# Hybrid encoder block on one core: projections from x as transposed in memory, the norm's roots applied to their results

**Profiler page.** How to read it: one execution, slowest core, us unless ns; L and a number is a source line. 1 busy time by engine, 2 the same in 40 slices (tenths; PEclk the granted TensorE clock), 3 DMA queues, 4 the chain that set the end, 5 groups by cost and what they waited for, 6 DMA issues and landing times.

```text
span 1293.2 us, 18580 instructions
## 1 busy us (share of the span) xinstructions
PE 1272.9 (98%) x6202; PEld 1022.0 (79%) x6202; DVE 998.6 (77%) x1507; ACT 769.5 (60%) x1154; POOL 148.3 (11%) x175
## 2 busy tenths in 40 slices
PE   7999999999999999999999999999999999999998
PEld 7999998866667666687678888888888888888886
DVE  6677569778888876676879887787878887887856
ACT  6487648577676875633445565646474565656470
POOL 3000036400000001322300001000010000000010
PEclk9999999999999999999999999999999999999999
DMA  6111200000000014200143746576574846575667
GB/s 222 34 54 41 74 1 1 1 2 9 9 10 9 10 48 165 91 9 23 62 136 87 175 109 159 126 169 134 146 170 94 191 97 170 110 170 133 164 140 250
DMA packets 40939, 123.02 MB, mean 95 GB/s; under 512 B 7378, under 2 KB 8082, under 8 KB 34484
## 3 DMA queue, kind: packets, MB, share of 16 engines
q0 software_dynamic: 7200, 52.43, 21.4%
q1 hardware_dynamic: 33684, 69.86, 15.5%
HBM read 62.34 MB, written 59.80 MB: 94 GB/s over the span
## 4 chain that ended last, share of the span: by engine, by line
PE 85%; DVE 7%; ACT 4%; issue 2%; DMA 1%; SPq 0%; POOL 0%; DVEq 0%; ACTq 0%
PE banks L2967 31%; PE banks L3039 15%; PE banks L100 7%; PE banks L102 7%; PE banks L101 7%; PE banks L1954 2%; PE banks L2060 2%; PE banks L2104 2%; PE banks L2107 2%; PE banks L2061 2%; PE banks L2105 2%; PE banks L2062 2%; ACT e_f L1567 1%; PE banks L1909 1%; PE banks L1933 1%
## 5 line engine op out<-in xcount | busy, mean ns | idle before, releaser
L2967 PE MATMUL banks<-x_hi,slot_h 128*128 128x512 f32 x616 | 242.9, 394 | 2.9 <-DVE slot_l L2653 1.4
L2967 PE MATMUL banks<-x_lo,slot_h 128*128 128x512 f32 x616 | 243.5, 395 | 0.0
L2967 PE MATMUL banks<-x_hi,slot_l 128*128 128x512 f32 x616 | 242.9, 394 | 0.0
L2435 ACT ACTIVATE slot_h<-up_raw 128x512 fp32r<-128x512 f32 x127 | 79.9, 630 | 174.5 <-PE banks L2967 170.2
L2967 PEld LDWEIGHTS banks<-x_hi,slot_h 128*128 128x128 f32 x616 | 115.6, 188 | 31.6 <-DVE slot_l L2653 2.2
L2967 PEld LDWEIGHTS banks<-x_lo,slot_h 128*128 128x128 f32 x616 | 115.6, 188 | 27.0
L2967 PEld LDWEIGHTS banks<-x_hi,slot_l 128*128 128x128 f32 x616 | 115.7, 188 | 26.9
L2513 ACT ACTIVATE staged<-banks 128x1024 f32<-128x1024 f32 x100 | 101.6, 1027 | 40.9 <-PE banks L3039 40.9
L3039 PE MATMUL banks<-dn_h,a_h 128*128 128x512 f32 x280 | 110.4, 394 | 0.0
L2418 POOL DMA_DIRECT2D down_sums<-staged x50 | 44.2, 885 | 571.0 <-ACT staged L2513 496.0
L3039 PE MATMUL banks<-dn_h,a_l 128*128 128x512 f32 x280 | 109.6, 391 | 0.0
(11 more groups left out here) (357 smaller groups left out, 2870.8 us busy)
## 6 DMA issues: line engine op xcount, KB each, us to landing
down_sums<-staged POOLq DMA_DIRECT2D x50, 1024.0 KB, 8.0
up_raw<-in_w_up SPq DMA_DIRECT2D x88, 256.0 KB, 3.7
dn_raw<-in_w_down SPq DMA_DIRECT2D x22, 512.0 KB, 6.7
win_raw<-in_w_in SPq DMA_DIRECT2D x11, 512.0 KB, 3.3
x_tm<-in_x_tm SPq DMA_DIRECT2D x8, 512.0 KB, 5.9
wo_raw<-in_w_out SPq DMA_DIRECT2D x16, 256.0 KB, 4.0
h<-in_x_tm SPq DMA_DIRECT2D x8, 512.0 KB, 5.7
down_sums<-h SPq DMA_DIRECT2D x3, 1024.0 KB, 6.6
```

What stands on the lines that cost most here:

```text
L2435: nc.scalar.activation(s_h[slot], x, ACT.Copy).then_inc(sem["up_hi"], 1)
L2967: ins = nc.tensor.matmul(o, s[slot][:, k], xs[w], start=fresh and k == 0 and n == 0, stop=k == 3 and n == 2, skip_group_check=not fresh)
```

**Old kernel.**

| | before |
|---|---|
| median of three | 1294.04 us |
| profiled execution, its own time | 1295.26 us |
| span of the profile | 1293.2 us |
| TensorE busy | 1272.9 us (98%) |
| VectorE busy | 998.6 us (77%) |
| ScalarE busy | 769.5 us (60%) |
| GpSimd busy | 148.3 us (11%) |
| share of TensorE in the chain that ended last | 85% |
| of VectorE | 7% |

**Computes.**

```
h = concat(meta_tokens, x)                       # 16 + 1024 tokens, 1024 wide
hn = h * rsqrt(mean(h * h) + 1e-6) * norm_mix_g
x_lru, g_lru, c_q, c_kv, k_pe = split(hn @ w_in) # 512, 512, 256, 128, 32 columns
xc = dwconv(x_lru)                               # 4 taps along the tokens
y_lru = rg_lru_bidir(xc) * gelu(g_lru)           # gates from xc, one scan in each direction
q = rmsnorm(c_q) @ w_uq ;  kv = rmsnorm(c_kv) @ w_ukv
... heads normed, rotary, dense attention over 1040 tokens -> y_mla
h = h + concat(rmsnorm(y_lru), rmsnorm(y_mla)) @ w_out
h = h + (silu(dwconv(rmsnorm(h) @ w_gate)) * (rmsnorm(h) @ w_up)) @ w_down
out = h without the 16 meta tokens
```

**Patch.** x also comes transposed from memory (`x_raw0` in two halves of the features for the first 272 tokens, `x_raw` for the others), is split without being scaled, and is projected. The gain of the norm is multiplied into the weights (tile 1 on VectorE, the others on GpSimd). x with the token on the partition is still loaded, for the sums of squares alone. Their reciprocal roots, set on the diagonals of eight matrices of 128x128 (and one of 16x16), are spread over all partitions by nine TensorE products against ones (units "R"), and ScalarE copies them to a row tile `x_rb`. VectorE, not ScalarE, now reads the x and g units, multiplying by `x_rb`; the gelu then runs over a whole tile in SBUF. The epsilons of the latent norms are multiplied by the variance, since c stays unscaled. The R units stand behind the first unit of tile x1. Only lines with work in them are shown; the old token loads, scalings, transposes and ScalarE reads that go are mostly cut.

```diff
     later_units.insert(later_units.index(("g", 1, 0)) + 1, ("st", 0, 0))
-    units = first_units + later_units
+    r_units = units_of("R", 0)
+    units = first_units + later_units[0:1] + r_units + later_units[1:]
...
+    AT = 7
+    ST_BANK = (AT + shared) % 8
     rest = [u for u in later_units[shared:] if u[0] != "st"]
-    bank_no = [n % 4 for n in range(len(first_units))] + [(4 + n) % 8 for n in range(shared)] +\
+    bank_no = list(range(len(first_units))) + [AT, 1, 3, 5] + [(AT + n) % 8 for n in range(1, shared)] +\
               [ST_BANK if u[0] == "st" else (ST_BANK + 1 + rest.index(u) % 7) % 8 for u in later_units[shared:]]
...
-    act_reads = [u for u in units if u[0] in "xGkg"]
-    dve_reads = [u for u in units if u[0] in ("c", "st")]
+    act_reads = [u for u in units if u[0] in "RGk"]
+    dve_reads = [u for u in first_units if u[0] == "c"] + [u for u in first_units if u[0] == "x"] +\
+                [u for t in (("x", 1), ("x", 2), ("c", 1), ("x", 3), ("c", 2), ("g", 0), ("st", 0), ("g", 1), ("g", 2), ("g", 3))
+                 for u in units_of(*t)]
...
         sp.dma_start(par, dram["par"]).then_inc(sem["par_in"], 16)
         sp.dma_start(ident, dram["ident"]).then_inc(sem["ident_in"], 16)
-        load_x(0)
-        load_x(1)
-        sp.dma_start(mix_g, dram["mix_g"].unsqueeze(0).broadcast_to([P, D])).then_inc(sem["mix_g_in"], 16)
         load_w(0)
-        load_x(2)
+        load_raw_0(0)
         load_w(1)
-        load_x(3)
-        load_x(4)
+        load_raw_0(1)
+        load_raw(1)
+        load_raw(2)
+        load_raw(3)
+        load_tm(0)
+        sp.dma_start(x_meta, dram["meta_tm"]).then_inc(sem["x_meta_in"], 16)
+        load_tm(1)
+        load_tm(2)
+        load_w(2)
+        load_tm(3)
         load_gw(0)
-        load_w(2)
-        for j in range(5, NL):
-            load_x(j)
...
+        def gain_w(n):
+            cols = ROPE if tiles[n][0] == "k" else P
+            pool.wait_ge(sem["w_in"][n % 3], 16 * (n // 3 + 1))
+            w = w_raw[n % 3][:, :, 0:cols]
+            nc.gpsimd.tensor_tensor(w, w, mix_g.unsqueeze(2).broadcast_to((P, KD, cols)), ALU.mult).then_inc(sem["w_gain"], 1)
+
+        pool.wait_ge(sem["par_in"], 16)
+        gain_w(0)
         softplus()
+        pool.wait_ge(sem["w_gain"], 2)
+        for n in range(2, len(tiles)):
+            gain_w(n)
...
+            act.wait_ge(sem["w_gain"], n + 1)
...
+            x, i = x_of(j)[0:n], x_col(j)
+            nc.scalar.activation(x, x, ACT.Square, accum_out=x_var[0:n, i:i + 1]).then_inc(sem["x_sq"], 1)
...
+        def std_x():
+            act.wait_ge(sem["x_var"], 2)
+            for n, ts in PARTS:
+                nc.scalar.activation(x_std[0:n, ts], x_var[0:n, ts], ACT.Sqrt).then_inc(sem["x_std"], 1)
...
+        def high_x(c, w):
+            c0, cn = LOAD_CH[c]
+            act.wait_ge(sem["xt_in"][3] if c else sem["xr_in"][w], 16)
+            nc.scalar.activation(xn_h[:, HALVES[w], c0:c0 + cn], x_raw[c][:, HALVES[w]], ACT.Copy).then_inc(sem["x_hi"], 1)
...
+        def copy_r():
+            for c, (c0, cn) in enumerate(((META, 4 * P), (META + 4 * P, 4 * P), (0, META))):
+                wait_unit(act, ("R", 0, c))
+                nc.scalar.activation(x_rb[:, c0:c0 + cn], ps(("R", 0, c))[:, 0:cn], ACT.Copy).then_inc(sem["read_act"], 1)
...
         def gelu(f):
-            if f:
-                act.wait_ge(sem["y_lru"], f)
-            for c, (c0, cn) in enumerate(CH):
-                wait_unit(act, ("g", f, c))
-                nc.scalar.activation(gel[:, c0:c0 + cn], ps(("g", f, c))[:, 0:cn], ACT.Gelu_apprx_tanh)\
-                  .then_inc(sem["read_act"], 1)
+            wait_read(act, ("g", f, 2))
+            nc.scalar.activation(gel, gel, ACT.Gelu_apprx_tanh).then_inc(sem["gelu"], 1)
...
+        act.wait_ge(sem["lam_e"], 1)
+        nc.scalar.activation(x_std[:, 0:1], con["lam_t"][:, 1, 0:1], ACT.Sqrt)
+
+        high_x(0, 0)
+        high_w(0)
+        high_x(0, 1)
+        high_w(1)
+        high_x(1, 0)
+        high_x(1, 1)
+        read_c(0, 0)
+        square_x(1)
+        square_x(2)
         square_x(0)
...
         square_x(4)
-        std_x(4)
...
         read_c(0, 1)
-        for c in range(2, len(LOAD_CH)):
-            read_x(0, c)
-            read_c(0, c)
+        for j in range(5, NL):
+            square_x(j)
+        std_x()
+        read_c(0, 2)
+        high_w(2)
+        high_gw(0)
+        read_c(0, 3)
+        copy_r()
...
+        def gain_w(n):
+            dve.wait_ge(sem["w_gain"], n)
+            dve.wait_ge(sem["w_in"][n % 3], 16 * (n // 3 + 1))
+            nc.vector.tensor_tensor(w_raw[n % 3], w_raw[n % 3], mix_g.unsqueeze(2).broadcast_to((P, KD, P)), ALU.mult)\
+              .then_inc(sem["w_gain"], 1)
...
+        def high_low_x(c):
+            c0, cn = LOAD_CH[c]
+            dve.wait_ge(sem["xr_in"][c - 2], 32)
+            for w in range(2):
+                link(nc.vector.tensor_copy(xn_h[:, HALVES[w], c0:c0 + cn], x_raw[c][:, HALVES[w]]))
+                low_part(c, w)
...
+        def low_part(c, w):
+            c0, cn = LOAD_CH[c]
+            nc.vector.tensor_tensor(xn_l[:, HALVES[w], c0:c0 + cn], x_raw[c][:, HALVES[w]],
+                                    f32(xn_h[:, HALVES[w], c0:c0 + cn]), ALU.subtract).then_inc(sem["x_lo"], 1)
...
+        def var_x():
+            dve.wait_ge(sem["x_sq"], NL)
+            for n, ts in PARTS:
+                nc.vector.tensor_scalar(x_var[0:n, ts], x_var[0:n, ts], 1.0 / D, EPS, ALU.mult, ALU.add)\
+                  .then_inc(sem["x_var"], 1)
+
+        def diag_x():
+            dve.wait_ge(sem["x_std"], 2)
+            for n, ts in PARTS:
+                link(nc.vector.reciprocal(x_r[0:n, ts], x_std[0:n, ts]))
+            dve.wait_ge(sem["ident_in"], 16)
+            nc.vector.tensor_tensor(x_dg, ident.unsqueeze(1).broadcast_to((P, XT, P)),
+                                    x_r[:, 0:XT].unsqueeze(2).broadcast_to((P, XT, P)), ALU.mult).then_inc(sem["x_dg"], 1)
+            nc.vector.tensor_scalar(x_dgm, ident[0:META, 0:META], x_r[0:META, XT:NT], None, ALU.mult)\
+              .then_inc(sem["x_dg"], 1)
+            dve.wait_ge(sem["x_var"], 2)
+            for n, ts in PARTS:
+                link(nc.vector.tensor_scalar(v_kv_eps[0:n, ts], x_var[0:n, ts], EPS, None, ALU.mult))
+                link(nc.vector.tensor_scalar(v_q_eps[0:n, ts], x_var[0:n, ts], EPS * EPS, None, ALU.mult))
...
+        def read_scaled(u, out):
+
+            c0, cn = chunk(u)
+            wait_unit(dve, u)
+            nc.vector.tensor_tensor(out, ps(u)[:, 0:cn], x_rb[:, c0:c0 + cn], ALU.mult).then_inc(sem["read_dve"], 1)
+
+        def read_x(f):
+            if f == 0:
+                dve.wait_ge(sem["set_up"], 3)
+                wait_read(dve, ("R", 0, 2))
+            else:
+                dve.wait_ge(sem["conv"], f)
+            for u in units_of("x", f):
+                c0, cn = chunk(u)
+                read_scaled(u, xpad[:, 2 + c0:2 + c0 + cn])
+
+        def read_g(f):
+            if f:
+                dve.wait_ge(sem["y_lru"], f)
+            for u in units_of("g", f):
+                c0, cn = chunk(u)
+                read_scaled(u, gel[:, c0:c0 + cn])
...
                 if d == 0:
                     nc.vector.tensor_tensor_scan(yl[:, f, :], A[0], X[0], 0.0, ALU.mult, ALU.add)\
                       .then_inc(sem["scanned"], 1)
+                    if f + 2 < LF:
+                        read_x(f + 2)
...
         def gate_out(f):
             dve.wait_ge(sem["lru_sum"], f + 1)
-            wait_read(dve, ("g", f, 2))
+            dve.wait_ge(sem["gelu"], f + 1)
...
         softplus_first()
-        var_x(0)
-        var_x(1)
-        scale_x(0)
-        scale_x(1)
+        low_x(0, 0)
         low_w(0)
...
+        gain_w(1)
+        low_x(0, 1)
         low_w(1)
...
+        low_x(1, 0)
+        low_x(1, 1)
+        high_low_x(2)
+        high_low_x(3)
+        low_c(0, 0)
+        low_c(0, 1)
+        var_x()
+        diag_x()
+        low_c(0, 2)
+        low_w(2)
+        low_gw(0)
+        low_c(0, 3)
+        read_x(0)
         conv(0)
         low_xc(0)
         low_w(3)
+        read_x(1)
         conv(1)
         low_w(4)
...
         low_w(9)
+        read_g(0)
+        low_w(10)
         gate_out(0)
-        low_w(10)
...
-        gate_out(1)
+        read_g(1)
         dve.wait_ge(sem["ukv_hi"], 1)
         nc.vector.tensor_tensor(ukv_l, ukv_raw, f32(ukv_h), ALU.subtract).then_inc(sem["ukv_lo"], 1)
+        gate_out(1)
+        read_g(2)
         gate_out(2)
+        read_g(3)
         gate_out(3)
...
-                if (kind, f) == ("x", 0) and k == KD // 2 and 2 * c + 3 < NL:
-                    transpose_x(2 * c + 3)
+                if (kind, f) == ("x", 0) and k % (KD // 2) == 0:
+                    pe.wait_ge(sem["x_lo"], 2 * c + 1 + k // (KD // 2))
...
+        def rows_of_r():
+
+            for c in range(3):
+                free_bank(("R", 0, c))
```

(127 more changed lines are left out.)

87 lines of the change are left out of this document (8 added, 79 removed).

**Outcome.** The kernel now needs 0.56% more time.

The changed kernel takes 1300.68 us (median of 15 runs, 1295.18 to 1305.76); the kernel before, run beside it, 1293.49 us (15 runs, 1291.81 to 1297.27). The ratio is 1.0056, 95% interval 1.0046 to 1.0067: slower by 7.2 us. The profiled execution took 1302.27 us and has a span of 1300.1 us, 6.9 us more than before.

A forecast was written before the change was run, and what follows sets the result against it. TensorE was taken as the limit nearly everywhere up to about 196 us, then VectorE and ScalarE as a second loop. 12.7 - 3.8 - 1.3 - 1.7 - 1.4 - 2.1 - 0.8 = 1.6 us off: 1292.4 us, range 1288.5 to 1296.5.

The forecast's parts named there:

- The first projections end 12.7 us sooner: Start of the front: without 6.3 us of transposes, the eight first units end near 35.7 us instead of 48.4.
- 3.8 us of idle time of TensorE before x1: Before tile x1: x(1,0) takes the bank of c(0,3), behind VectorE's diagonals and splits; TensorE idles about 3.8 us.
- 1.3 us for the roots' products, 1.7 us for the first scaled read: Around x1: the products of roots cost 1.3 us, and x(1,1) waits 1.7 us for the first scaled read.
- Gates 0 start 4.5 us sooner: After x1: convolution and split release the first gates near 55.0 us, about 4.5 us ahead of before.
- The recurrence is a second loop that gives part of the lead back, 2.1 us by the third gates: VectorE and ScalarE loop: scaled reads add 1.6 us, twice; TensorE's 4.5 us lead shrinks to 2.4 by the third gates.
- 0.8 us at the end for one gelu over the whole tile: End of the front: one gelu over 1040 columns, where a short one of 346 followed the product, loses about 0.8 us.
- the gain passes hold 20 passes of VectorE by 0.3 us each, 1298.4 us: In the loop: GpSimd's gain multiplications hold VectorE's passes 0.3 us each, twenty times, giving 1298.4 us; slower overall had chance 0.24.

The follow-up runs named there:

- two other kernels: The changed kernel with the roots' products ahead of the first unit of x1, 1294.47 us; the changed kernel with 44 identity products before x1, 1297.27 us.
- the series of 25: 25 runs of the kernel before, unchanged, timed beside four of the follow-up kernels: 1293.05 us.

**Why the prediction was wrong.**

Forecast were 1292.4 us, 1.6 us faster; measured were 1300.68 us, 7.2 us slower.

**The main cause of the outcome: VectorE's passes are held by GpSimd's gain passes.** With the ten passes of GpSimd from tile x1 on left out, the kernel took 1292.48 us, 8.2 us less. With each of them replaced by a fill of 1.8 us that reads nothing, for which ScalarE waits all the same, it took 1291.24 us. So neither the delay of the weights nor GpSimd's being busy costs the time: in these traces a VectorE pass with its inputs in SBUF and a GpSimd pass that reads SBUF don't run side by side. By the page "SBUF — State Buffer" of the Trainium skill, section "SBUF: two separate sides", the two share a pair of ports that whichever starts first holds "for the whole instruction", and a VectorE pass with two SBUF inputs contends "only against a GpSimd op that reads SBUF". By that rule the trace agrees: the split beside a multiplying GpSimd took 2.93 us, beside a filling one 1.22. Who starts first decided here too: the split of a gate's weights before x1 took 2.38 us when GpSimd's pass had begun 0.21 us ahead of it, and 0.68 us in two other kernels, where it began 0.06 and 0.04 us ahead of GpSimd, whose pass then took 2.38 and 2.40 us instead of 1.90. Those two kernels had the same loads and gain passes up to there, so such a meeting hangs on a few tenths of a microsecond; how often it falls either way in the 15 runs isn't known.

**The second cause: the place of the roots' products.** Behind the first unit of x1 they wait for VectorE's held splits, which they don't need, and VectorE waits 8.16 us for them. Put ahead of that unit alone, the kernel took 1294.47 us, 6.2 us less, though in its trace VectorE's passes were also held by only 7.1 us instead of 12.4. With the gain passes left out as well it took 1286.35 us, 14.3 us less; against the kernel that only leaves out the gain passes that is 6.1 us for the place, with no pass of VectorE held by a gain pass in either.

Step by step:

- *The first projections end 12.7 us sooner.* Right: 13.0 us (the last unit of c0 is read at 34.97, 47.96 before). The loads, the split and the missing transposes were priced well.
- *3.8 us of idle time of TensorE before x1, behind VectorE's diagonals and splits.* The step that failed first: 6.45 us. The order of waits was right, but the 3.8 us, given without their terms, left no room for a hold: two passes of VectorE there, 1.22 and 0.69 us when free, took 2.93 and 2.38, 3.4 us more. With the gain passes left out the wait was 3.13 us.
- *The clock.* Not in the sum at all. After the 6.45 us TensorE worked at 0.50 of its clock (1.2 GHz, the lower level), so that ten products started 0.29 us apart instead of 0.16: 1.3 us. The page "TensorE: Matmul & The Clock Gate" of the Trainium skill, section "What's actually happening", states that the throttled clock is the default and activity releases it; the trace agrees as far as the fall behind idle time goes.
- *1.3 us for the roots' products, 1.7 us for the first scaled read.* 2.3 and 0.97 us, together about right, with two errors that nearly cancel. The prediction had seen that these follow each other, but took the place as given and put no price on it.
- *Gates 0 start 4.5 us sooner.* 1.0 us: 58.19 against 59.21.
- *The recurrence is a second loop that gives part of the lead back, 2.1 us by the third gates.* Two reads of 1.6 us would have made 3.2; why 2.1 were taken off isn't said. The mechanism was right, the size was not: gates 2 lost 5.7 us of lead. VectorE's reads of x cost 1.26 us each, a little under the 1.6 forecast, but a scan and a split were held by 1.58 and 1.70 us, TensorE stood 3.89 us in gates 2 for the c splits, and its clock fell again, about 1.6 us. With x2 and x3 read by ScalarE instead, the kernel took 1295.63 us, 5.1 us less: the reads also moved VectorE's passes into those of GpSimd.
- *0.8 us at the end for one gelu over the whole tile.* 1.04 us (the deficit grows from 4.77 to 5.81 us). About right; from the last read of g0 to the first sum of q it is 49.37 us, and 49.36 with the gain passes left out, so the pass of VectorE held by 1.70 us in that stretch (156.40) cost nothing.
- *Named as the strongest way to be slower, outside the sum: the gain passes hold 20 passes of VectorE by 0.3 us each, 1298.4 us.* The right mechanism with the wrong shape: nine passes were held, seven of them by 1.6 to 1.7 us, 12.4 us in all. The 0.3 us are what one row of before shows: a split beside a GpSimd pass took 1.52 us instead of 1.22. It had started 0.44 us before that pass ended, at 164.00, and ended 1.08 us behind it, as far behind as the split before x1 now does: an overlap of a fraction. The term stood beside the sum and should have stood in it.

Of the 7.2 us a part goes with the clock. Over the 15 runs of the changed kernel the mean granted clock was 0.991 to 0.998; the three runs at 0.997 or 0.998 took 1295.18, 1298.28 and 1296.29 us, the two at 0.991 took 1305.35 and 1305.76. The runs of the kernel before whose clock was recorded were at 0.996 to 1.000, and seven of them, at 0.997 or 0.998 in the series of 25, took 1292.77 to 1296.44 us, so at a like clock the changed kernel is slower by less than 7.2 us. That falls in with the slow products behind TensorE's waits, about 2.9 us in the profiled execution, but doesn't prove what comes from what. How much of the difference would stay with a clock that never falls isn't settled: keeping TensorE busy in the gap before x1 gave 3.4 us, with the start of x1 later by 2.9 us. The last 1.1 us, behind the first sum of q, are not explained either; the spans of the other kernels differ there by more than that (1094.8 to 1097.5 us from the first sum to the end, 1097.0 before, 1098.1 after).

**What to carry to other kernels.**

Before work is given to an idle GpSimd, look at what VectorE does at the same time: price each meeting with a VectorE pass that takes its inputs from SBUF at the whole length of the GpSimd pass, not at a share, and see whether that VectorE pass is one that TensorE waits for. Work that another engine waits for and that needs little goes ahead of a unit that waits for something else. And price a wait of TensorE above its length, since products behind it may run at half the clock.

**What the runs showed of the hardware.**

- A GpSimd product over 128x1024 float32 takes 1.90 us alone; a VectorE split started 0.05 us behind it ended 1.08 us behind its end. It goes the other way too: a gain pass that started at 79.20 us, during a scan that ended at 80.26, took 2.75 us, and products of GpSimd over 128x8, 0.19 to 0.20 us elsewhere, took 1.01 to 1.18 us between 8 and 24 us beside VectorE's splits of 1.2 us.
- VectorE's scaled reads, with one input in PSUM and one in SBUF, took 1.34 us for three units both within such a pass (80.18 us) and without one (111.87 us). A fill of GpSimd (1.80 us for 2048 columns) held none of the splits, scans and products beside it. It can be held itself: a fill that started at 116.82 us, during the first pass of the convolution (116.60 to 117.41, one tensor in, from SBUF), took 2.36 us.
- The clock doesn't follow the length of one idle stretch alone. Before x1 TensorE idled 3.13 us with the gain passes left out, and the clock stayed in full; with the fills it idled 3.26 us and the products behind it ran at about half; with the roots' products ahead it idled 2.43 us directly behind them, and the clock from 39 to 43 us was 0.57.
- A product of the float32 identity, 128x128, appears as two instructions in the trace: 44 of them stand as 88, 0.11 us from start to start (9.7 us in all). The estimate of 5.8 us for the filling had taken ten instructions in 1.32 us of the kernel before for ten products.
